# The output normalisation of the first three blocks on GpSimd instead of VectorE, in a hybrid decoder layer on 8 cores

**Profile.** The page is one execution under the profiler, slowest core; times in us unless marked ns, Lnnn a source line. Parts: engine busy times, 40 slices in busy tenths (PEclk is TensorE's granted clock), DMA queues, the critical chain, the costliest instruction groups (busy, mean ns, idle before and its releaser), DMA issues.

```text
span 355.4 us, 7406 instructions; the slowest of 8 cores (347.3 to 355.4 us)
## 1 busy us (share of the span) xinstructions
PE 324.1 (91%) x2454; PEld 165.3 (47%) x2454; DVE 239.1 (67%) x469; ACT 164.1 (46%) x355; POOL 57.5 (16%) x111
## 2 busy tenths in 40 slices
PE   7799999979899939969999999889999999989991
PEld 2454585435444414535764454345444444445440
DVE  0736398448894755968997815787896703878984
ACT  2654561685041468453533234882532326941252
POOL 2263130200120140021022112001002200000022
PEclk9999999999999978989999999999999999999997
DMA  6999999999979999996000899999000179800024
GB/s 180 291 338 302 301 301 200 184 173 142 151 123 237 247 224 225 200 298 171 2 8 0 196 205 181 237 287 230 2 1 18 61 155 290 252 3 2 0 118 177
DMA packets 27604, 59.64 MB, mean 168 GB/s; under 512 B 3264, under 2 KB 13632, under 8 KB 27552
## 3 DMA queue, kind: packets, MB, share of 16 engines
q1 hardware_dynamic: 21312, 47.38, 48.3%
q0 software_dynamic: 5248, 10.84, 20.0%
q10 hardware_dynamic: 1008, 0.96, 1.0%
HBM read 57.30 MB, written 12.32 MB: 196 GB/s over the span
## 4 chain that ended last, share of the span: by engine, by line
PE 62%; DMA 20%; DVE 5%; SPq 5%; issue 5%; POOL 1%; ACT 1%; POOLq 0%; DVEq 0%; ACTq 0%
PE pb L439 31%; PE pb L525 16%; DMA u<-ud 11%; DMA stg<-w_in 6%; PE pb L449 5%; DMA win<-w_in 4%; SPq L414 3%; PE pb L551 2%; PE pb L469 2%; SPq L1620 1%; PE pb L480 1%; PE pb L502 1%; PE pb L426 1%; PE pb L460 1%; DVE stg L1141 1%
## 5 line engine op out<-in xcount | busy, mean ns | idle before, releaser
L439 PE MATMUL pb<-hT,win 128*128 128x512 bf16 (+1 forms) x832 | 182.5, 372 | 4.0 <-DMA win<-w_in 1.8
L439 PEld LDWEIGHTS pb<-hT,win 128*128 128x128 bf16 x832 | 78.7, 98 | 93.4 <-issue 13.6
L525 PE MATMUL pb<-wout,u 128*128 128x512 bf16 x256 | 56.2, 379 | 0.3 <-DVE sza L1164 0.3
L525 PEld LDWEIGHTS pb<-wout,u 128*128 128x128 bf16 x256 | 24.9, 98 | 30.0 <-issue 0.5
L1119 DVE TENSOR_REDUCE nmx<-pb 128x2 f32<-128x512 f32 x32 | 20.6, 684 | 25.1 <-PE pb L460 25.1
L882 ACT ACTIVATE yq<-stg 128x1024 bf16<-128x1024 f32 x15 | 15.9, 1057 | 38.2 <-DVE stg L1232 38.2
L851 ACT ACTIVATE p<-pb,nmx 128x256 bf16<-128x256 f32 x64 | 29.7, 492 | 6.8 <-DVE nmx L1119 6.8
L449 PE MATMUL pb<-u,w 128*32 128x512 bf16 x384 | 24.6, 401 | 7.3 <-DMA u<-ud 7.3
L1232 DVE TENSOR_TENSOR stg<-stg,pb 128x512 f32<-128x512 f32 x30 | 19.6, 683 | 10.3 <-PE pb L525 7.5
L1224 DVE SCALAR_TENSOR_TENSOR stg<-stg,rs,gfin 128x1024 f32<-128x1024 f32 x15 | 19.2, 1281 | 5.3 <-POOL rs L1495 4.9
L778 ACT ACTIVATE xh<-xpr 128x1024 bf16<-128x1024 f32 x13 | 13.7, 1054 | 17.5 <-DMA xpr<-xp 10.6
(11 more groups left out here) (172 smaller groups left out, 413.8 us busy)
## 6 DMA issues: line engine op xcount, KB each, us to landing
stg<-xp SPq DMA_DIRECT2D x16, 512.0 KB, 8.0
yp<-stg SPq DMA_DIRECT2D x15, 512.0 KB, 11.5
stg<-w_in SPq DMA_DIRECT2D x13, 512.0 KB, 11.2
xpr<-xp SPq DMA_DIRECT2D x12, 512.0 KB, 10.0
u<-ud SPq DMA_DIRECT2D x27, 135.0 KB, 6.9
win<-w_in POOLq DMA_DIRECT2D x3, 1024.0 KB, 17.0
stg<-w_mem SPq DMA_DIRECT2D x4, 512.0 KB, 18.3
wout<-w_out POOLq DMA_DIRECT2D x1, 2048.0 KB, 36.4
```

Source lines behind the costliest of these rows:

```text
L439: i = pe.matmul(p[:, cols], lhsT=win[:, c, k, :], rhs=hT[b % 2][:, k, cols], start=(k == 0), stop=(k == 7))
L525: i = pe.matmul(banks[t, half][:], lhsT=o[:, k, t * 128:(t + 1) * 128], rhs=wout[:, k, half * 512:(half + 1) * 512], start=(k == 0), stop= ...
```

**Old kernel.**

- time, median of 3 runs: 355.01 us (353.08 to 357.74)
- the profiled execution: 356.99 us, span 355.4 us on the slowest core, 347.3 to 355.4 over the cores
- TensorE busy: 324.1 us, 91%
- VectorE busy: 239.1 us, 67%, 469 instructions
- ScalarE busy: 164.1 us, 46%
- GpSimd busy: 57.5 us, 16%, 111 instructions
- chain that ended last: TensorE 62%, DMA 20%, VectorE 5%

**Task.**

```
h = rmsnorm(x, g_norm); proj = h @ w_in            # 1024 -> 3200 columns
out_a = bg * conv3(cg * v) * silu(za)              # 384 channels
out_b = silu(layernorm(conv31(ab * sigmoid(gb)))) * silu(zb)   # 384 channels
out_x = cross_attn(q, mem_k, mem_v) * silu(zx)     # 4 heads of 64
x = x + concat(out_a, out_b, out_x) @ w_out
y = rmsnorm(x, g_final)                            # what the change is about

def rmsnorm(x, g):
    out = xf * lax.rsqrt(jnp.mean(xf * xf, axis=-1, keepdims=True) + EPS)
    return out * g
```

**Change tried.** For the twelve prompt tiles of blocks 0 to 2, GpSimd multiplies the tile by the root (f32, in place) and then by the gain (f32, in place), right behind the root of each tile and in its `out_round`; VectorE's one instruction for these tiles is gone. The sample tile and block 3 stay as they were. Waits on the finished tile go to the new semaphore for the twelve.

```diff
+        def normed(n):
+
+            return (g_norm, n + 1) if n < 12 else (v_norm, n - 11)
...
-                    if t:
+                    if t and b == 3:
                         out_norm(b, t - 1)
...
                 if g0 is not None:
                     mask_o_s(g0 + 1)
-                if b < 3:
-                    out_norm(b, 3)
...
                     n = NO[b, t]
                     on.wait_ge(c_sq2, n + 1)
                     if n >= 4:
-                        on.wait_ge(v_norm, n - 3)
+                        on.wait_ge(*normed(n - 4))
                     rsqrt(rs2[:, n % 4:n % 4 + 1], ss2[:, n % 4:n % 4 + 1], 1.0 / 1024, 1, g_rs2)
+                    if n < 12:
+                        x = x_res((b, t))[0]
+                        on.wait_ge(d_gfin, 16)
+                        on.wait_ge(g_rs2, n + 1)
+                        pool.tensor_scalar(out=x, in0=x, scalar1=rs2[:, n % 4:n % 4 + 1], scalar2=None, op0=ALU.mult).then_inc(g_self, 1)
+                        own[0] += 1
+                        on.wait_ge(g_self, own[0])
+                        pool.tensor_tensor(out=x, in0=x, in1=gfin[:], op=ALU.mult).then_inc(g_norm, 1)
...
             def store_y(b, t):
                 n = NO[b, t]
-                on.wait_ge(v_norm, n + 1)
+                on.wait_ge(*normed(n))
```

More of the change, by code:

```diff
@@ L244, in build_nc @@
         d_res_s, d_ys = sem("dma_res_s"), sem("dma_ys")
-        v_warm = sem("warm")
+        v_warm, g_norm = sem("warm"), sem("y_norm_pool")
         c_sqh, g_rsl, v_xg, c_norm, v_norml = sem("last_square"), sem("last_rsqrt"), sem("last_by_gain"), sem("last_norm_act"), sem("last_norm_dve")
@@ L1701, in sync_program @@
             for t in range(3):
-                on.wait_ge(v_norm, NO[3, t] + 1)
+                on.wait_ge(*normed(NO[3, t]))
                 sp.dma_start(out=yp[1536 + 128 * t:1664 + 128 * t, :], in_=x_res((3, t))[0]).then_inc(d_yl[t], 16)
```

**Effect.** Change in run time: +5.4%.

The kernel with the change takes 374.18 us (median of 4 runs, 372.31 to 376.75) against 355.11 us before: a ratio of 1.0537, 95% interval 1.0444 to 1.0631. It is slower by 19 us, where 2.7 us were forecast.

The account below looks back on a forecast made before the run. It took TensorE, busy for 91% of the span, to bound the kernel: 355.0 us + 3.1 lost at the end of block 0 - 0.4 gained later = 357.7 us. It predicted 357.8 us, 354.6 to 361.8 in 8 of 10 cases.

Parts of the forecast that it names:

- the mechanism at the end of block 0: End of block 0: GpSimd's four rounds delay two input roots, so VectorE's second scaling starts 3.1 us later; TensorE loses that.
- the length of a round: On GpSimd, each output tile: root 0.89 us, two passes with hand-overs 3.3 us, together a round of 4.2 us.
- The sentence on how it could be slower: VectorE and GpSimd hinder each other at f32 tiles: round 5.4 us, delay about 8 us, kernel 363 us; over 2% slower, chance 0.12.
- nothing urgent behind block 1's rounds: Ends of blocks 1 and 2: GpSimd has nothing urgent behind the rounds, so the added work there is free.
- the second leg by the loads: Block 0's delay also holds up two input loads, ScalarE's square at 153.22 and its next gate; mostly swallows the probabilities' delay.
- the gain of 0.4 us: Beginning of block 2: TensorE waits 0.4 us less for a scaled tile, with 15.4 us of work off VectorE.
- The rival: Follow-up theory: GpSimd's f32 passes cost time wherever they are, through VectorE beside them or the clock; no chance given.

**Why the prediction was wrong.**

It forecast 357.8 us (its sum gives 357.7), a change within 2%; measured were 374.2 us.

**The main cause.** GpSimd works its instructions off in order. The four output tiles at the end of a block now keep it for 26 us (four rounds of 6.5 us: the tile's root, then the two passes over it), and behind them stand the roots of the next input tiles, which take 0.9 us each. VectorE waits for these roots with all that stands behind them in its own order, and TensorE waits for VectorE: 11.3 us at the first turned probabilities of block 1 (core 0) and 5.9 us at the sums of the sample convolution in block 2. The stage up to block 1's output projection grew from 73.1 to 82.8 us in the profiled executions (it was 69.6 us with block 0 as before and block 1 alone on GpSimd), the next from 81.5 to 88.3 us, the last from 67.1 to 66.8 us. With all passes kept, and those of three tiles of block 0 and two of block 1 put behind the input roots, the kernel took 1.0069 of the time before instead of 1.0537. With block 0 alone on GpSimd it took 1.0385, with block 1 alone 1.0175.

**Right: the mechanism at the end of block 0.** The prediction named the delayed input roots and the chain through VectorE's second scaling, and that is where over half of the time went: 13 of the 19 us with block 0 alone on GpSimd.

**Wrong: the length of a round, the step that failed.** The prediction had 4.2 us for a root and the two passes behind it, from a fill of 0.96 us for the first pass, a product of 1.94 us with bf16 output for the second and two hand-overs of 0.15 us (which add up to 3.2 us, and not to the 3.3 us that it wrote). The first pass measured 2.85 us, the second 2.35 us, the round 6.5 us. The price of the first pass came from an instruction that reads nothing, and that was no stand-in for one that reads and writes f32. Four rounds are then 26 us instead of 17, and the second scaling comes 12.1 us later on core 0 (141.80 against 129.75) instead of 3.1. The sentence on how it could be slower had the delay at 8 us with a round of 5.4 us and named hindrance between VectorE and GpSimd. It wasn't that: VectorE stood idle for most of the rounds of block 0, and all twelve first passes on core 0 took 2.85 or 2.86 us, wherever they ran.

**Wrong: nothing urgent behind block 1's rounds.** Two of block 2's four input roots do stand ahead of these rounds, but behind them are the loads of sample keys and values (at 208.0 us before) and the other two input roots (212.9). With the forecast round, four would have ended at about 206, in front of both, and the gap would have hidden the mistake. With 6.5 us they ended at 225, and TensorE waited 5.9 us. The same wrong size made this loss too, 6.8 us of the stage; but the sum had no line for it, since the order behind the rounds was not written down with its times.

**Half right: the second leg by the loads.** The prediction saw the delay reach TensorE twice: through the probabilities, and through ScalarE's square at 153.2 us, which it let come as much later as the loads of its tile. It said that the time is lost only once, and so it was, but on the first leg. In the changed kernel core 0 issued these loads 13.9 us later and began the square 10.3 us later; by then TensorE had stood still for 11.3 us at the probabilities, and its wait for the gate behind the square was shorter than before (1.4 against 3.0 us). That the square follows the issue held only while the stores were sent together just ahead of the loads. With the input roots put first the stores were spread over 12 to 14 us instead of 2 to 3, and the loads landed 5.6 us after their issue instead of 17.4 us; counted from the start of block 0's output projection they were issued 9.4 us later and the square began 2.0 us earlier (medians of the cores). With the loads put ahead of the stores, and issued some 3 us earlier than before, they landed after 8.8 us.

**Not seen: the gain of 0.4 us.** The sum took off 0.4 us of waiting for a scaled input tile at the beginning of block 2. With the twelve multiplications off VectorE and the input roots first, the stage to block 2's output projection kept its 81.5 us.

**Not a price per pass.** With the first pass left out (the kernel then lacks the root in these outputs), a round is 3.6 us and fits between ScalarE's squares, and 28.2 us of passes changed the time by 0.0% (ratio 0.9967 to 1.0037). With both passes, 62 us of them cost 19 us. What counted in these runs was whether the rounds end before the next instruction that someone waits for.

**What the clock added.** On core 4, the slowest after, the granted clock in the 18 us of the wait was 0.69, and still 0.64 in the 8 us behind it; in its stretch 129 to 146 us before it was 0.92. The levels are 2.4 and 1.2 GHz; on core 0, eight transposes took 1.01 us right after the wait and 0.61 us without it. This core needed 88.2 us for the stage to block 1 where the median took 82.8. How much of that is the clock alone was not tried.

**The rival.** GpSimd's passes do slow VectorE where both are busy: with the passes put beside the softmax, four scalings of bf16 probabilities took 3.36 us instead of 0.87. In the change as made the same scalings kept their mean (281 ns before, 282 ns after), and so did those of the input tiles (0.75 us). The kernel with passes and loads reordered is still 0.45% slower than before, with 71.9 us in the stage to block 1 against 69.6 us where block 0 is as before; that these longer scalings make it is likely, but was not isolated.

**What to carry to other kernels.**

When work moves to an engine that is mostly idle and goes through its instructions in order, write down the next instruction on it that someone waits for, and the time at which it is needed, at each place where work is put; then see whether the work ends before it. Take the duration from a row with the same operation, types and number of operands read, and if there is none, widen the range by the factor that is unknown. Small roots that open other engines' stages go ahead of bulk work, as here, where moving them took 17 of 19 us away.

**What the runs showed of the hardware.**

- On GpSimd a multiplication of 128x1024 f32 in place by a scalar took 2.85 us with the scalar per partition and 2.78 us with a constant, longer than the product of two f32 tiles of that size (2.35 us) and three times a bf16 fill (0.96 us). VectorE did both multiplications in one instruction of 1.28 us, and its multiplication of a tile of that size by a root, f32 in and bf16 out, takes 0.75 us. The Trainium skill, "GPSIMD Engine Reference", Engine selection, calls operations with one input roughly line-rate and those with two about 2 times slower than VectorE; the second is near what is seen (2.35 against 1.28 us), the first isn't (2.85 against 0.75 us), and the measured rows decide. Why the pass with one operand is the longer one stays open.
- In the same order of instructions, VectorE's bf16 scaling went from 0.28 us to a mean of 0.83 us beside GpSimd's passes (slowest core of the kernel with the roots and loads first, 112 to 150 us), and its reductions from PSUM did not change at 0.68 us.
- Two loads of 512 KB each that were issued right behind four stores of that size landed after 17.4 us (median of the cores). Issued ahead of the stores, some 3 us earlier, they landed after 8.8 us; issued later, behind stores that were spread over 12 to 14 us, after 5.6 us.
